# Forgetting attention: the decay of the keys added by matmuls in PSUM instead of through a table from DRAM

## The edit

`cumT`, its copy, the three DMAs, the masks added by GpSimd and their waits go. Each head's scores get the keys' decay as further matmuls that accumulate in the same bank: a column of `logs`, spread over 128 columns as weights, against a constant triangle followed by ones. Both heads of a pair now share one bank, and TensorE waits for its own last matmul of the first head before it begins the second. VectorE adds the queries' decay and a constant mask in the one instruction that it had before.

```diff
-    s += [("gdn", 0, 0), ("gdn", 0, 1), ("cum", 0), ("cum", 1), ("cumT",)]
+    s += [("gdn", 0, 0), ("gdn", 0, 1), ("cum", 0), ("cum", 1)]
...
-            fox.append([("fs", b, hp, j) for j in range(2)])
+            fox.append(("fs", b, hp))
...
-        cmask = cst[:, C_CMASK:C_CMASK + P]
+        fmask = cst[:, C_ZERO:C_ZERO + 2 * P]
...
-                    if kind == "cumT":
-                        pool.wait_ge(*drained(L, step))
-                        pool.dma_start(cum_rows[L], cumT[0:FH, :]).then_inc(cum_out, 16)
-                    if step == ("at", 1):
-                        pool.wait_ge(cum_out, 16 * (L + 1))
-                        pool.wait_ge(*filled(L, ("t4", 3, 1)))
-                        every = cum_rows[L].unsqueeze(0)
-                        pool.wait_ge(*drained(L, ("at", 1)))
-                        pool.dma_start(cdiag, every[:, :, 0:P].broadcast_to([P, FH, P])).then_inc(cdiag_in, 16)
-                        pool.dma_start(ckeys, every.broadcast_to([P, FH, T])).then_inc(ckeys_in, 16)
-                        pool.wait_ge(cdiag_in, 16 * (L + 1))
-                        nc.gpsimd.tensor_tensor(cdiag, cdiag, each(cmask, FH), ALU.add).then_inc(cmask_added, 1)
-                        pool.wait_ge(ckeys_in, 16 * (L + 1))
-                        nc.gpsimd.tensor_tensor(ckeys[:, :, P:T], ckeys[:, :, P:T], each(cmask, FH), ALU.add).then_inc(cmask_added, 1)
...
-                    elif kind == "cumT":
-                        mm(ps[0:FH, 0:T], logs[:, 0, 0:FH], tri_ones, start=True, stop=False)
-                        last = mm(ps[0:FH, P:T], logs[:, 1, 0:FH], tri, start=False, stop=True)
...
-                        _, b, hp, j = step
+                        _, b, hp = step
...
-                        for ps2, j in blocks:
+                        for j in range(2):
+                            hd = 2 * hp + j
                             rows = slice(j * FD, (j + 1) * FD)
-                            ends[j] = mm(ps2[:, 0:width], fq[rows, hp, b * P:(b + 1) * P], fk[rows, hp, 0:width], start=True, stop=True)
+                            if j:
+                                links[0] += 1
+                                last.then_inc(pe_step, 1)
+                                pe.wait_ge(pe_step, links[0])
+                            mm(ps[:, j * T:j * T + width], fq[rows, hp, b * P:(b + 1) * P], fk[rows, hp, 0:width], start=True, stop=False)
+
+                            last = mm(ps[:, j * T:j * T + width], logs[:, 0, hd:hd + 1].broadcast_to([P, P]), tri_ones[:, 0:width], start=False, stop=b == 0)
+                            if b:
+                                last = mm(ps[:, j * T + P:(j + 1) * T], logs[:, 1, hd:hd + 1].broadcast_to([P, P]), tri, start=False, stop=True)
...
-                        if j == 0 and hp == 0:
-                            dve.wait_ge(cmask_added, 2 * L + b + 1)
                         dve.wait_ge(*filled(L, step))
...
-                        STT(fE[:, hp % 2, j, 0:w], ps[:, 0:w], cneg[:, b, hd:hd + 1], ckeys[:, hd, :] if b else cdiag[:, hd, :], ALU.add, ALU.add).then_inc(done, 1)
...
+                        for j in range(2):
+                            hd = 2 * hp + j
+                            last = STT(fE[:, hp % 2, j, 0:w], ps[:, j * T:j * T + w], cneg[:, b, hd:hd + 1], fmask[:, T - w:T], ALU.add, ALU.add)
+                        last.then_inc(done, 1)
```

More of the change, by code:

```diff
@@ L95, in steps @@
         for hp in range(4):
-            fox.append([("fs", b, hp, j) for j in range(2)])
+            fox.append(("fs", b, hp))
             if hp:
-                fox += [[("pt", b, hp - 1)], [("fo", b, hp - 1)]]
-        fox += [[("pt", b, 3)], [("fo", b, 3)], [("foT", b)]]
+                fox += [("pt", b, hp - 1), ("fo", b, hp - 1)]
+        fox += [("pt", b, 3), ("fo", b, 3), ("foT", b)]
     def gate(n):
@@ L115, in steps @@
         chain.append([("onorm", b)])
-    fill = [sum(fox[i:i + 3], []) for i in range(0, len(fox), 3)] + gate(0) + gate(1) + br(0) + [[]] + br(1) + gate(2)[:1] + [[]] + gate(2)[1:]
+    fill = [fox[i:i + 3] for i in range(0, len(fox), 3)] + gate(0) + gate(1) + br(0) + [[]] + br(1) + gate(2)[:1] + [[]] + gate(2)[1:]
     tail = [("oT", 0), ("oT", 1)]
@@ L199, with build @@
 LO_SPLIT_AT = lo_splits()
-def build(nc, x, weights, params, lnrows, consts, experts, cum_rows, out):
+def build(nc, x, weights, params, lnrows, consts, experts, out):
     with ExitStack() as ctx:
@@ L247, in build @@
         sq = at(6656, 512)
-        ckeys = at(18444, 2048).rearrange("p (h t) -> p h t", h=FH)
-        cdiag = at(20492, 1024).rearrange("p (h t) -> p h t", h=FH)
         cT = at(7168, 12 * 256).rearrange("p (k t) -> p k t", k=12)
@@ L292, in build @@
         smallT = at(6656, T)
-        cumT = at(6656, T)
         sm = sb("sm", 32)[:, :].rearrange("p (b n) -> p b n", b=2)
@@ L347, in build @@
         bank_drained = [sem(f"bank_drained{i}") for i in range(NBANK)]
-        dve_step, act_step = sem("dve_step"), sem("act_step")
+        dve_step, act_step, pe_step = sem("dve_step"), sem("act_step"), sem("pe_step")
         sp_neg, sp_exp, sp_one, sp_ln, logs_ready = (sem(n) for n in ("sp_neg", "sp_exp", "sp_one", "sp_ln", "logs_ready"))
@@ L353, in build @@
         fmax_ready, fexp_ready = sem("fmax_ready"), sem("fexp_ready")
-        cum_out, ckeys_in, cdiag_in, cmask_added = (sem(n) for n in ("cum_out", "ckeys_in", "cdiag_in", "cmask_added"))
         oss_ready, ors_ready, on_ready = (sem(n) for n in ("oss_ready", "ors_ready", "on_ready"))
@@ L518, in _ @@
             mm, tp = nc.tensor.matmul, nc.tensor.transpose
+            links = [0]
             pe.wait_ge(ident_in, 16)
@@ L596, in _ @@
                     ps = psum[:, bk, :]
-                    both = kind in ("fs", "pool", "z", "fv", "gate", "br", "pg") or kind == "out" and step[1] == 0
+                    both = kind in ("pool", "z", "fv", "gate", "br", "pg") or kind == "out" and step[1] == 0
                     blocks = [(ps, step[-1])]
@@ L948, in _ @@
                                 act.wait_ge(ss_ready, n - 1)
-                            if step == ("tr", 0, 0):
-                                act.wait_ge(cum_out, 16 * (L + 1))
                             AC(sq, ps, ACT.Square).then_inc(sq_ready, 1)
@@ L955, in _ @@
                     if kind == "fs":
-                        _, b, hp, j = step
-                        if j == 0:
-                            continue
+                        _, b, hp = step
                         act.wait_ge(fmax_ready, L * 8 + b * 4 + hp + 1)
@@ L980, in _ @@
                         last = AC(smallT[0:16, :], ps[0:16, 0:T], ACT.Copy)
-                    elif kind == "cumT":
-                        last = AC(cumT[0:FH, :], ps[0:FH, 0:T], ACT.Copy)
                     elif kind == "pool":
@@ L1352, in _ @@
                     elif kind == "fs":
-                        _, b, hp, j = step
+                        _, b, hp = step
                         w = (b + 1) * P
-                        hd = 2 * hp + j
-                        if j == 0 and hp == 0:
-                            dve.wait_ge(cmask_added, 2 * L + b + 1)
                         dve.wait_ge(*filled(L, step))
-                        if j == 0 and hp >= 2:
+                        if hp >= 2:
                             dve.wait_ge(*filled(L, ("pt", b, hp - 2)))
-                        elif j == 0 and b:
+                        elif b:
                             dve.wait_ge(*filled(L, ("pt", 0, hp + 2)))
-                        STT(fE[:, hp % 2, j, 0:w], ps[:, 0:w], cneg[:, b, hd:hd + 1], ckeys[:, hd, :] if b else cdiag[:, hd, :], ALU.add, ALU.add).then_inc(done, 1)
[L1364 to L1367, removed]
+                        for j in range(2):
+                            hd = 2 * hp + j
+                            last = STT(fE[:, hp % 2, j, 0:w], ps[:, j * T:j * T + w], cneg[:, b, hd:hd + 1], fmask[:, T - w:T], ALU.add, ALU.add)
+                        last.then_inc(done, 1)
+                        dve.wait_ge(*drained(L, step))
+                        nc.vector.tensor_reduce(fmax[:, b, 2 * hp:2 * hp + 2], fE[:, hp % 2, :, 0:w], AX_X, ALU.max, negate=True).then_inc(fmax_ready, 1)
                     elif kind == "fo":
@@ L1505 @@
     args = [nc.dram_tensor(n + "_dram", a.shape, F32, kind="ExternalInput").ap() for n, a in arrays.items()]
-    cum_rows = nc.dram_tensor("cum_dram", (DEPTH, FH, T), F32, kind="Internal").ap()
     out = nc.dram_tensor("out_dram", (T, D), F32, kind="ExternalOutput").ap()
-    build(nc, *args, cum_rows, out)
+    build(nc, *args, out)
     r = run_bass_kernel_spmd(nc, [{n + "_dram": a for n, a in arrays.items()}], core_ids=[0])
```

## The computation

```python
def forgetting_attention(q, k, v, f_logit):
    cum = jnp.cumsum(jax.nn.log_sigmoid(f_logit.astype(jnp.float32)), axis=1)
    cum_k = cum.transpose(0, 2, 1)[:, :, None, :]
    ...
    def block(args):
        qi, ci, start = args
        s = jnp.einsum('bqhd,bkhd->bhqk', qi, k).astype(jnp.float32) * scale
        s = s + ci[..., None] - cum_k
        qpos = start + jnp.arange(Q_BLOCK)
        causal = qpos[:, None] >= kpos[None, :]
        s = jnp.where(causal, s, -jnp.inf)
        pr = jax.nn.softmax(s, axis=-1).astype(v.dtype)
        return jnp.einsum('bhqk,bkhd->bqhd', pr, v)
```

## Where the time went without the edit

| | us |
|---|---|
| median of 3 runs | 2149.86 |
| lowest, highest | 2147.89, 2151.16 |
| the profiled execution's own time | 2147.89 |
| its span in the trace | 2146.1 |
| TensorE busy | 1807.5 (84%) |
| VectorE busy | 1415.8 (66%) |
| ScalarE busy | 1026.1 (48%) |
| GpSimd busy | 769.7 (36%) |

### Its profile

How to read it: one execution, slowest core, us unless ns; L and a number is a source line. 1 busy time by engine, 2 the same in 40 slices (tenths; PEclk the granted TensorE clock), 3 DMA queues, 4 the chain that set the end, 5 groups by cost and what they waited for, 6 DMA issues and landing times. The chain is left out here.

```text
span 2146.1 us, 29035 instructions
## 1 busy us (share of the span) xinstructions
PE 1807.5 (84%) x6952; PEld 1063.1 (50%) x6952; DVE 1415.8 (66%) x3386; ACT 1026.1 (48%) x2323; POOL 769.7 (36%) x614
## 2 busy tenths in 40 slices
PE   8989998968788778778799899989787887878876
PEld 7988777923232222223289787778322322323222
DVE  5764555677777677776567645556777776777764
ACT  5744354454554544444347444444445444444443
POOL 0020000145555556665300200001465555565653
PEclk9999999989999999999999999999899999999999
DMA  6422444789999999999744233446799999999996
GB/s 261 143 93 97 138 142 162 261 353 427 427 428 428 427 427 427 428 428 428 318 141 147 76 112 131 148 159 249 320 428 427 428 427 427 427 428 428 428 427 291
DMA packets 106126, 659.43 MB, mean 307 GB/s; under 512 B 11824, under 2 KB 11968, under 8 KB 39616
## 3 DMA queue, kind: packets, MB, share of 16 engines
q0 software_dynamic: 75232, 545.52, 60.5%
q1 hardware_dynamic: 30816, 112.91, 15.1%
HBM read 657.32 MB, written 1.06 MB: 307 GB/s over the span
## 5 line engine op out<-in xcount | busy, mean ns | idle before, releaser
L584 PE MATMUL acc<-arena 128*128 128x512 f32 x1536 | 767.3, 631 | 234.0 <-ACT arena L909 232.4
L505 POOL DMA_INDIRECT arena<-experts_dram,stage x384 | 526.1, 1370 | 343.3 <-PE acc L584 238.4
L1232 DVE CUSTOM_DVE_ANT_0 arena<-arena,h 128x1024 f32<-128x1024 f32 x384 | 470.7, 1226 | 252.4 <-DMA arena<-experts_dram,stage 162.7
L584 PEld LDWEIGHTS acc<-arena 128*128 128x128 f32 x1536 | 274.6, 195 | 715.1 <-issue 715.0
L903 ACT ACTIVATE gel<-dots 128x1 f32<-128x1 f32 x512 | 103.1, 201 | 519.3 <-DVE dots L1232 518.7
L1138 DVE TENSOR_TENSOR raw_r<-raw,w_hi 128x1024 fp32r<-128x1024 f32 x200 | 236.5, 1220 | 148.4 <-ACT w_hi L845 147.3
L584 PE MATMUL acc<-hidden,arena 128*128 128x512 f32 x512 | 246.5, 615 | 25.7 <-ACT arena L909 23.4
L845 ACT ACTIVATE w_hi<-raw 128x1024 fp32r<-128x1024 f32 x200 | 203.0, 1053 | 127.3 <-DMA raw<-weights_dram 98.2
L909 ACT ACTIVATE arena<-cst,gw 128x128 f32<-128x128 f32 x512 | 205.6, 401 | 88.3 <-ACT gw L906 39.1
L505 POOL DMA_INDIRECT hidden<-experts_dram,stage x128 | 165.6, 1294 | 133.6 <-PE acc L584 99.2
L1232 DVE CUSTOM_DVE_ANT_0 hidden<-hidden,h 128x1024 f32<-128x1024 f32 x128 | 157.0, 1228 | 68.3 <-issue 39.8
(11 more groups left out here) (254 smaller groups left out, 2112.3 us busy)
## 6 DMA issues: line engine op xcount, KB each, us to landing
raw<-weights_dram SPq DMA_DIRECT2D x208, 512.0 KB, 3.4
arena<-experts_dram,stage POOLq DMA_INDIRECT x384, 13.5
lnr<-lnrows_dram POOLq DMA_DIRECT2D x4, 1024.0 KB, 5.2
arena<-cum_dram POOLq DMA_DIRECT2D x2, 1024.0 KB, 9.5
hidden<-experts_dram,stage POOLq DMA_INDIRECT x128, 13.7
cst<-consts_dram SPq DMA_DIRECT2D x1, 1640.0 KB, 14.5
par<-params_dram POOLq DMA_DIRECT2D x2, 616.0 KB, 11.0
h<-x_dram SPq DMA_DIRECT2D x2, 512.0 KB, 5.1
```

Source lines behind the costliest of these rows:

```text
L505: nc.gpsimd.indirect_dma_start(slots[i % RING][:, :], None, experts[:, :], bass.IndirectOffsetOnAxis(stage[:, i:i + 1], 0)).then_inc(slot_ ...
L584: last = mm(acc[:, c * 512:(c + 1) * 512], diag[:, i % 4, :], slots[i % RING][:, D + c * 512:D + (c + 1) * 512], start=False, stop=ends)
L1232: nc.vector.tensor_tensor_reduce(slots[s][:, 0:D], slots[s][:, 0:D], h[:, b, :], 1.0, 0.0, ALU.mult, ALU.add, dots[:, i:i + 1]).then_inc(d ...
```

## Timing with the edit

Change in run time: +1.2%.

The changed kernel takes 2175.83 us (median of 4 runs, 2174.72 to 2176.99) against 2150.51 us before: ratio 1.0122, 95% interval 1.0108 to 1.0137. It is 25.3 us slower. The range given ended at 2169.

What follows compares the result with a forecast made beforehand. TensorE sets the fox stretch's pace. Per layer, 10.2 us added, less 1.4 in the gap, 0.5 earlier start and 0.7 `cumT`, leaves 7.6; less 2.7 clock, 4.9, near 10 for two: 2160 us, range 2151 to 2169.

Steps and rivals of the forecast that it cites:

- The direction: slower: Whole kernel: slower, since matmuls added to TensorE's list in the fox stretch count nearly in full; chance 0.77.
- The removed table gives about 0.5 us a layer: First scores of the fox stretch: without the key-table wait VectorE starts at about 132.5 instead of 133.01 us, some 0.5 back.
- A pair of heads grows by 0.7 us in block 0 and 1.85 in block 1: Fox scores on TensorE: pairs grow from 0.36 to 1.06 us and from 0.57 to 2.41; four of each, 10.2 a layer.
- The clock gives back 2.7 us a layer: Groups after TensorE's 3.17 us gap: slowed ones (1.91 for 1.06 us) cost about 2.7, returned with the gap partly filled.
- The matmuls that made the table's rows (`cumT`) give 0.7 us a layer: TensorE: a 256-wide and a 128-wide matmul go, saving 0.7 us a layer.
- The strongest way to the other side: Block 1 product waits (longest 1.95 us) absorb most added matmuls, clock stays up: about 3 us gained a layer, 2144; faster 0.09.

## Afterwards

### Why the prediction was wrong

The main cause of the slowdown is matmul time added to TensorE's in-order list in the forgetting attention. Part of it was hidden in the gap ahead of the first transposes, none in the waits ahead of the products with the values, and more than half of it comes from how the matmuls stand, not from how many they are. With the key table taken away and nothing added the kernel took 2143.85 us. With the decay matmuls added while the two heads kept their two banks it took 2156.32, 12.5 more. With the heads in one bank, the wait between them and the decay matmuls of each head behind its own scores, as in the change, it took 2175.83, another 19.5. One bank and the wait without the decay matmuls took 2155.30, 11.5 more than without the table. So the two by themselves make 24 of the 32 us, and the other 8 come only with both, when the rows change between 64 and 128 at each head.

Point by point ("the fox stretch" is the forgetting attention of one layer, from the transposes ahead of its first scores to its last output transposes; block 0 and 1 are the query blocks, with 128 and 256 keys):

- *The direction: slower, since the added matmuls count nearly in full.* Right. The fox stretches grew by 23.8 us in the profiled executions, and the medians by 25.3.
- *The removed table gives about 0.5 us a layer, as VectorE would start about 1.2 us after the first scores in place of 1.7, and the first two pairs of heads (1.4 us) fall into the gap behind them.* The gain didn't come: in the change VectorE started 1.90 us after the first scores (134.08 and 132.18 us). The hiding was right in kind: the matmuls of the first two pairs took 3.66 us in place of 0.71, and the first transposes came 4.03 us after the first scores, where it had been 3.89. Taken away alone, the table brought these transposes 1.2 us forward and the kernel 6.1 us in all.
- *A pair of heads grows by 0.7 us in block 0 and 1.85 in block 1.* This term was mis-sized, and it is nearly half of the miss. Pairs grew by 1.28 (0.42 to 1.70) and 2.36 (0.63 to 2.99). Four of each make 14.6 us a layer, where 10.2 was forecast; without the first two, which fall into the gap, 12.0 where 8.8 was. That is 3.2 of the 7.3 us by which layer one outgrew the forecast (12.2 for 4.9). The forecast took half of a group of two pairs, 0.36 and 0.57 us, for a pair before the change; a pair alone took 0.42 and 0.63. The prices came from groups in which every matmul has 128 rows and the next weights load under the one before: 0.225 us at 128 columns, doubled for 256. Here each head alternates between scores of 64 rows and decay matmuls of 128, and the scores of 256 columns held TensorE for 0.62 us. With the scores over 128 rows the same matmul took 0.43, the weights behind it loaded under it, and the kernel took 2161.50 us, 14.3 less than with the change. Pair lengths at the higher clock account for 4 x (0.43 + 0.44) = 3.5 us a layer of that, 7.0 in all. The rest goes with the clock: in layer one of that run no group was slowed (granted clock 1.00), where the changed kernel lost 4.6 us. In its layer two a pair behind a wait of 2.09 us was slowed, as in the change, but took 3.87 us. That run doesn't show why the clock stayed up.
- *The clock gives back 2.7 us a layer when the first gap is filled.* This step failed, and it is most of the rest of the miss: 3.1 us in layer one. The gap shrank from 3.17 us to 0.37, and still the next groups took 1.91 and 1.51 us in place of 1.06. The slow groups there cost 1.5 us in layer one, where they had cost 2.6. But in block 1 the clock fell again behind a wait of 2.10 us, as it had behind 1.95, and now there were more matmuls for it to slow: the pair there took 5.44 us (granted clock 0.50, that is 1.2 GHz) in place of 2.99. By the starts of the groups, slow clock cost 4.6 us in layer one after the change and 4.2 before, so none came back. Nor does the length of the first gap alone decide. With the shared bank and no decay matmuls it was 1.57 us in both layers; behind it the granted clock stayed at 1.00 in layer one (136.10 to 139.92 us), and in layer two groups were slowed to 1.91 us. The mean granted clock of the fox stretch in layer one was 0.90 before and 0.92 after; a tenth of 51.58 us and 0.08 of 63.76 are both about 5 us (stretches view; columns: length, busy time of PE, PEld, DVE, ACT and POOL, granted clock, DMA share, GB/s; first the kernel before):

```profile
127.93:179.51 51.58, 42.81 (x325) 39.26 (x324) 24.23 (x57) 18.82 (x54) 14.65 (x10) 0.90 0.11 43
```

```profile
128.80:192.56 63.76, 57.54 (x373) 48.71 (x372) 24.62 (x57) 18.93 (x54) 9.98 (x8) 0.92 0.03 11
```

- *The matmuls that made the table's rows (`cumT`) give 0.7 us a layer.* Not seen: outside the fox stretches the profiled execution of the changed kernel took 4.6 us more than the one before (2047.2 and 2042.6 us), which hides a gain of that size.
- *The strongest way to the other side: the waits before the products take up the added matmuls.* They took up nothing. Those waits summed to 4.66 us in layer one before (0.47, 0.52, 0.99, 1.95 and 0.73) and to 4.46 after (0.38, 0.52, 0.73, 2.10 and 0.73). A product waits for the transposes to be copied, the copy stands behind the exponentials of the next pair, and these wait for its scores. So longer scores move the wait instead of filling it: the product with the longest wait started 4.45 us after the end of the pair of scores ahead of it (162.14 to 166.59 us), and 4.48 after the change (171.38 to 175.86).

The Trainium skill states in TensorEngine Tiling (Array Packing), Key Properties, that a change of the tiling mode, and not just of the tile, drains TensorE. The traces agree with that for the change between 64 rows and 128: 0.62 us for the scores of 64 rows ahead of a matmul of 128, 0.43 with 128 rows on both sides.

### What to carry to other kernels

Price an added matmul by a row with the same neighbours, not by the best rate in the trace: here scores of 64 rows and 128 columns ahead of a matmul of 128 rows held TensorE for 0.42 us, against 0.22 to 0.23 with 128 rows on both sides. Two heads in two halves of the rows, side by side in two banks, took 0.63 us, as much as one of them alone; both in one bank, with a wait, took 1.38 before anything was added. And a wait in an in-order list can hold new work only if its end doesn't hang on that work: follow what ends it before counting it as room (4.66 us of such waits a layer here took up nothing).

### What the runs showed of the hardware beyond that

TensorE's wait for its own last matmul, between the two heads of a pair, was expected to cost 0.16 us a pair wherever it stood. Behind a change of rows it costs 0.13 (the last decay matmul to the next head's scores: 0.44 us with it, 0.31 without). With 128 rows throughout, the same step took 0.44 to 0.45 us in place of 0.22 to 0.23, and the scores after it 0.53 in place of 0.43; their weights load only 0.25 us after the loads before them have ended, with the matmul itself. That makes about 0.3 us. So the two stops don't add up in these runs: behind a change of rows the wait cost less than half of what it cost without one.
